# Router logits in four column tiles, one-pass job gates and later low parts in a mixture-of-experts trunk

**Profile.** How to read it: one execution, slowest core, us unless ns; L and a number is a source line. 1 busy time by engine, 2 the same in 40 slices (tenths; PEclk the granted TensorE clock), 3 DMA queues, 4 the chain that set the end, 5 groups by cost and what they waited for, 6 DMA issues and landing times. The chain is left out here.

```text
span 936.9 us, 12069 instructions
## 1 busy us (share of the span) xinstructions
PE 898.7 (96%) x4808; PEld 760.3 (81%) x4808; DVE 753.1 (80%) x842; ACT 601.9 (64%) x640; POOL 5.7 (1%) x24
## 2 busy tenths in 40 slices
PE   6999999999999999999899898899999999999997
PEld 6998888888888888888688787678888888888885
DVE  3799946889889988986776757757888988988984
ACT  5559345677777777774744634446777777777771
POOL 1000000000000000000000000000000000000000
PEclk8999988999999999999999999999999999999999
DMA  7952012499999999999374500041899999999971
GB/s 231 329 181 90 1 45 91 146 373 389 375 345 388 375 364 378 355 382 346 100 223 164 190 1 1 2 168 57 286 352 390 373 374 378 364 369 366 360 289 48
DMA packets 106224, 235.21 MB, mean 251 GB/s; under 512 B 6250, under 2 KB 15500, under 8 KB 106162
## 3 DMA queue, kind: packets, MB, share of 16 engines
q1 hardware_dynamic: 106048, 234.18, 70.1%
q10 hardware_dynamic: 114, 0.18, 0.1%
HBM read 232.25 MB, written 1.05 MB: 249 GB/s over the span
## 5 line engine op out<-in xcount | busy, mean ns | idle before, releaser
L214 DVE TENSOR_TENSOR lo<-raw,hi 128x2048 fp32r<-128x2048 f32 x218 | 498.9, 2290 | 88.9 <-ACT hi L208 85.5
L208 ACT CAST hi<-raw 128x2048 fp32r<-128x2048 f32 x218 | 417.3, 1914 | 173.1 <-PE ps L161 162.6
L159 PE MATMUL ps<-hi,moe_xg_hi 128*128 128x512 f32 x512 | 203.2, 397 | 1.8 <-PE ps L161 1.8
L161 PE MATMUL ps<-hi,moe_xg_lo 128*128 128x512 f32 x512 | 199.8, 390 | 0.0
L160 PE MATMUL ps<-lo,moe_xg_hi 128*128 128x512 f32 x512 | 199.4, 389 | 0.0
L159 PEld LDWEIGHTS ps<-hi,moe_xg_hi 128*128 128x128 f32 x512 | 96.2, 188 | 23.5 <-DVE moe_gu L920 4.2
L161 PEld LDWEIGHTS ps<-hi,moe_xg_lo 128*128 128x128 f32 x512 | 96.1, 188 | 20.6
L160 PEld LDWEIGHTS ps<-lo,moe_xg_hi 128*128 128x128 f32 x512 | 96.3, 188 | 18.9
L159 PE MATMUL ps<-hi,moe_gut_hi 128*128 128x512 f32 x256 | 99.6, 389 | 0.0
L160 PE MATMUL ps<-lo,moe_gut_hi 128*128 128x512 f32 x256 | 99.6, 389 | 0.0
L161 PE MATMUL ps<-hi,moe_gut_lo 128*128 128x512 f32 x256 | 99.6, 389 | 0.0
(11 more groups left out here) (311 smaller groups left out, 1123.6 us busy)
## 6 DMA issues: line engine op xcount, KB each, us to landing
raw<-in_moe_w SPq DMA_DIRECT2D x192, 1024.0 KB, 7.1
raw<-in_a_w_in SPq DMA_DIRECT2D x8, 1024.0 KB, 8.9
raw<-in_w_kv SPq DMA_DIRECT2D x6, 1024.0 KB, 7.6
raw<-in_a_w_out SPq DMA_DIRECT2D x4, 1024.0 KB, 7.6
raw<-in_b_w_in SPq DMA_DIRECT2D x4, 1024.0 KB, 5.2
raw<-in_b_w_out SPq DMA_DIRECT2D x4, 1024.0 KB, 5.7
h<-in_x SPq DMA_DIRECT2D x2, 512.0 KB, 6.7
out<-h SPq DMA_DIRECT2D x2, 512.0 KB, 3.7
```

What stands on the lines that cost most here:

```text
L159: pe.matmul(out, x[0], w[0], start=start, stop=False)
L161: return pe.matmul(out, x[1], w[0], start=False, stop=stop)
L208: self.nc.scalar.copy(self.M.hi[:, n % PARTS], self.M.raw[:, n % RAWS]).then_inc(self.hi, self.counted(n))
L214: eng.tensor_tensor(self.M.lo[:, x], self.M.raw[:, n % RAWS], self.M.hi[:, x], ALU.subtract).then_inc(self.lo, self.counted(n))
```

**Old kernel.**

| | us |
|---|---|
| median of 3 runs | 938.05 |
| lowest, highest | 937.98, 938.51 |
| the profiled execution, its own time | 938.66 |
| its span | 936.9 |
| TensorE matmuls busy | 898.7 (96%) |
| VectorE busy | 753.1 (80%) |
| ScalarE busy | 601.9 (64%) |

**Reference program.**

```python
def moe_ffn(h, router_w, router_bias, w1, w3, w2):      # h: 256 tokens x 1024
    hf = h.reshape(-1, d)
    scores = jax.nn.sigmoid((hf @ router_w).astype(jnp.float32))      # 256 x 16
    biased = scores + router_bias
    grp = biased.reshape(-1, N_EXPERT_GROUPS, EXPERTS_PER_GROUP)      # 4 groups of 4
    g_sel = jnp.argmax(lax.top_k(grp, TOP_K)[0].sum(-1), axis=-1)
    in_grp = (jnp.arange(N_EXPERTS) // EXPERTS_PER_GROUP)[None, :] == g_sel[:, None]
    _, top_idx = lax.top_k(jnp.where(in_grp, biased, -jnp.inf), TOP_K)
    top_w = jnp.take_along_axis(scores, top_idx, axis=-1)
    top_w = top_w / top_w.sum(-1, keepdims=True)
    gate = (jax.nn.one_hot(top_idx, N_EXPERTS) * top_w[..., None]).sum(1)
    for e in range(N_EXPERTS):                                        # D_EXPERT = 512
        y = (jax.nn.silu(hf @ w1[e]) * (hf @ w3[e])) @ w2[e]
        out = out + gate[:, e:e + 1] * y
    return out
```

**Patch.** The router logits are formed the other way round. The router weights, padded to 32 columns for each of the eight k chunks, are what TensorE holds, and the 256 tokens stream past. Chunks i and i + 4 of the order 0, 4, 1, 5, 2, 6, 3, 7 accumulate in column tile i, that is in 32 PSUM partitions. ScalarE copies the four partial sums (`logT`), and one product with a stacked identity (`stack`) for each token tile adds them and turns them back. The job gates are fp32r products with the high and low parts of the gates side by side, ten columns, and VectorE adds the two halves where ScalarE copied the result. ScalarE makes the high parts of `h` behind the scores, and VectorE the low parts behind the picks; ScalarE's split of chunk `base + 2` moves behind the counts. The 36 fillers behind the logits become 4 and 24. The constants are set up by GpSimd at the kernel's start, and the load of the router weights waits for GpSimd.

```diff
--- before.py
+++ after.py
@@ -33,6 +33,7 @@
 MOE_CHUNKS = 96
+LGROUP = 32
 CONV0, MOE0, ATT0, MOE1 = 0, 12, 108, 124
@@ -96,7 +97,8 @@
         self.stat = sb("stat", [P, 8])
-        self.rw = sb("rw", [P, KC, EXPERTS])
+        self.rw = sb("rw", [P, KC, LGROUP])
+        self.stack = sb("stack", [P, EXPERTS])
         self.rb = sb("rb", [P, EXPERTS])
@@ -139,6 +141,8 @@
         self.g4r = sb("g4r", [P, TC, EPG + 1])
+        self.g4h = sb("g4h", [P, TC, 2, EPG + 1], F32R)
+        self.logT = sb("logT", [P, SEQ])
         self.counts = sb("counts", [P, EGROUPS])
@@ -360,7 +364,8 @@
                 st.load(sp, i)
-            sp.dma_start(M.rw[:], T["router_w"].rearrange("(k p) e -> p k e", p=P)).then_inc(s_small, 16)
+            sp.wait_ge(s_pool, 4)
+            sp.dma_start(M.rw[:, :, 0:EXPERTS], T["router_w"].rearrange("(k p) e -> p k e", p=P)).then_inc(s_small, 16)
             sp.dma_start(M.rb[:], T["router_bias"].partition_broadcast(P)).then_inc(s_small, 16)
@@ -374,7 +379,11 @@
             chain(g.tensor_copy(M.identb[:], M.ident[:]))
-            pool.wait_ge(s_pool, 3)
+            chain(g.memset(M.rw[:], 0.0))
+            chain(g.memset(M.stack[:], 0.0))
+            for j in range(P // LGROUP):
+                ps = slice(LGROUP * j, LGROUP * j + EXPERTS)
+                chain(g.tensor_copy(M.stack[ps, :], M.ident[ps, ps]))
             g.memset(U[:, :, 0:TAPS - 1], 0.0).then_inc(s_const, 1)
@@ -751,24 +760,25 @@
         for c in range(TC):
-            mm = pe.matmul(M.ps[:, SPARE, j * (EPG + 1):(j + 1) * (EPG + 1)],
-                           M.pick[:, c, j * P:(j + 1) * P].bitcast(F32), M.g4r[:, c], start=(c == 0),
-                           stop=(c == TC - 1))
+            mm = pe.matmul(M.ps[:, SPARE, 2 * j * (EPG + 1):2 * (j + 1) * (EPG + 1)], M.pick[:, c, j * P:(j + 1) * P],
+                           M.g4h[:, c].rearrange("p x e -> p (x e)"), start=(c == 0), stop=(c == TC - 1))
     mm.then_inc(s.jg, 1)
...
 
-def act_job_gates(nc, act, M, X):
-    act.wait_ge(X.s.jg, 1)
-    n = X.jobs * (EPG + 1)
-    nc.scalar.copy(M.jgate[:, 0:X.jobs], M.ps[:, SPARE, 0:n].rearrange("p (j e) -> p j e", j=X.jobs)
-                   ).then_inc(X.s.jge, 1)
-    act.wait_ge(X.s.jge, 1)
+def dve_job_gates(nc, dve, M, X):
+    dve.wait_ge(X.s.jg, 1)
+    both_parts = M.ps[:, SPARE, 0:2 * X.jobs * (EPG + 1)].rearrange("p (j x e) -> p j x e", j=X.jobs, x=2)
+    nc.vector.tensor_copy(M.jgate[:, 0:X.jobs], both_parts[:, :, 0]).then_inc(X.s.jge, 1)
+    dve.wait_ge(X.s.jge, 1)
+    nc.vector.tensor_tensor(M.jgate[:, 0:X.jobs], M.jgate[:, 0:X.jobs], both_parts[:, :, 1], ALU.add
+                            ).then_inc(X.s.jge, 1)
+    dve.wait_ge(X.s.jge, 2)
 
...
     s = X.s
-    pe.wait_ge(s.jge, 1)
+    pe.wait_ge(s.jge, 2)
     if half:
@@ -881,7 +891,7 @@
             if e == 0:
-                act_job_gates(nc, act, M, X)
+                act.wait_ge(s.jge, 2)
             st.wait_used(act, X.base + i)
@@ -944,9 +954,9 @@
     s = X.s
-    s_sumsq, s_var, s_std, s_rstd, s_turned, s_hTa, s_hTd, s_logits, s_score, s_ch, s_gm, s_rank, s_counts, s_ovf = (
+    s_sumsq, s_var, s_std, s_rstd, s_turned, s_hTa, s_hTd, s_logits, s_score, s_ch, s_gm, s_rank, s_counts, s_ovf, s_parts, s_logT = (
         sem(f"{t}_{k}") for k in ("sumsq", "meansq", "std", "rstd", "h_turned", "hT_act", "hT_dve", "logits", "scores",
-                                  "chain", "groups", "ranks", "counts", "overflow"))
+                                  "chain", "groups", "ranks", "counts", "overflow", "logit_parts", "logT"))
     LOGITS, RANKS = 4, 6
@@ -1038,17 +1048,19 @@
             keep_clock(pe, M, SPARE, 16)
-            for k in range(KC):
-                if k < 4:
-                    pe.wait_ge(s_hTa, k + 1)
-                else:
-                    pe.wait_ge(s_hTd, k - 3)
-                for c in range(TC):
-                    mm = pe.matmul(M.ps[:, LOGITS + c, 0:EXPERTS], M.hT[:, k, c * P:(c + 1) * P], M.rw[:, k],
-                                   start=(k == 0), stop=(k == KC - 1))
-                    if k == KC - 1:
-                        mm.then_inc(s_logits, 1)
-            keep_clock(pe, M, SPARE, 36)
+            for i in range(KC):
+                k = 4 * (i % 2) + i // 2
+                pe.wait_ge(s_hTa if k < 4 else s_hTd, i // 2 + 1)
+                j = i % 4
+                mm = pe.matmul(M.ps[LGROUP * j:LGROUP * (j + 1), LOGITS, 0:SEQ], M.rw[:, k], M.hT[:, k],
+                               start=(i < 4), stop=(i >= 4))
+            mm.then_inc(s_parts, 1)
+            keep_clock(pe, M, SPARE, 4)
+            for c in range(TC):
+                pe.wait_ge(s_logT, c + 1)
+                pe.matmul(M.ps[:, LOGITS + 1, c * 64:c * 64 + EXPERTS], M.logT[:, c * P:(c + 1) * P], M.stack[:],
+                          start=True, stop=True).then_inc(s_logits, 1)
+            keep_clock(pe, M, SPARE, 24)
             pe.wait_ge(s_gm, 1)
@@ -1081,17 +1093,20 @@
             a.activation(M.counts[:, 0:2], M.stat[:, 6:8], ACT.Sigmoid)
-            a.copy(M.hpart[0][:, 0], M.h[:, 0]).then_inc(s.h_hi, 1)
+            act.wait_ge(s_parts, 1)
             for c in range(TC):
-                act.wait_ge(s_logits, c + 1)
-                a.activation(score[:, c], M.ps[:, LOGITS + c, 0:EXPERTS], ACT.Sigmoid, scale=M.stat[:, 6 + c:7 + c]
-                             ).then_inc(s_score, 1)
-            a.copy(M.hpart[0][:, 1], M.h[:, 1]).then_inc(s.h_hi, 1)
-            st.split_hi(act, base + PRE_HI)
+                a.copy(M.logT[:, c * P:(c + 1) * P], M.ps[:, LOGITS, c * P:(c + 1) * P]).then_inc(s_logT, 1)
+            act.wait_ge(s_logits, TC)
+            for c in range(TC):
+                a.activation(score[:, c], M.ps[:, LOGITS + 1, c * 64:c * 64 + EXPERTS], ACT.Sigmoid,
+                             scale=M.stat[:, 6 + c:7 + c]).then_inc(s_score, 1)
+            for c in range(TC):
+                a.copy(M.hpart[0][:, c], M.h[:, c]).then_inc(s.h_hi, 1)
             act.wait_ge(s_score, TC)
...
             a.copy(M.counts[:], M.ps[:, LOGITS, 64:68]).then_inc(s_counts, 1)
+            st.split_hi(act, base + PRE_HI)
             act_take_gather(nc, act, M, X)
@@ -1124,9 +1139,6 @@
             v.reciprocal(M.stat[:, 6:8], M.stat[:, 4:6]).then_inc(s_rstd, 1)
-            dve.wait_ge(s.h_hi, 1)
-            v.tensor_tensor(M.hpart[1][:, 0], M.h[:, 0], M.hpart[0][:, 0], ALU.subtract).then_inc(s.h_lo, 1)
-
@@ -1154,8 +1166,9 @@
                 v.tensor_scalar(M.pick[:, c], slots, M.pos[:, c:c + 1], None, ALU.is_equal).then_inc(s.pick, 1)
-            dve.wait_ge(s.h_hi, 2)
-            v.tensor_tensor(M.hpart[1][:, 1], M.h[:, 1], M.hpart[0][:, 1], ALU.subtract).then_inc(s.h_lo, 1)
+            for c in range(TC):
+                dve.wait_ge(s.h_hi, c + 1)
+                v.tensor_tensor(M.hpart[1][:, c], M.h[:, c], M.hpart[0][:, c], ALU.subtract).then_inc(s.h_lo, 1)
 
@@ -1184,7 +1197,8 @@
             ln(v.tensor_tensor(M.g4r[:, :, 0:EPG], w, gscale.unsqueeze(2).to_broadcast([P, TC, EPG]), ALU.mult))
-            dve.sem_inc(s.gates, 1)
+            ln(v.tensor_copy(M.g4h[:, :, 0], M.g4r[:]))
+            v.tensor_tensor(M.g4h[:, :, 1], M.g4r[:], M.g4h[:, :, 0].bitcast(F32), ALU.subtract).then_inc(s.gates, 1)
             dve.wait_ge(s_counts, 1)
@@ -1192,7 +1206,7 @@
             dve.sem_inc(s_ovf, 1)
-            dve.wait_ge(s.jge, 1)
+            dve_job_gates(nc, dve, M, X)
             dve_experts(nc, dve, M, X)
@@ -1210,7 +1224,7 @@
                     dve_take_gather(nc, dve, M, O, k)
-                dve.wait_ge(O.s.jge, 1)
+                dve_job_gates(nc, dve, M, O)
                 dve_experts(nc, dve, M, O)
```

**Outcome.** Run time went up by 0.62%.

The changed kernel takes 945.16 us (median of 7 runs, 942.16 to 948.91) against 938.51 us (median of 7, 937.23 to 941.85) for the kernel before: a ratio of 1.0062, 95% interval 1.0032 to 1.0092, so slower. 934.4 us was forecast. The profiled execution took 942.34 us, with a span of 940.6. It is one of the three fastest of the seven (942.16 to 942.34 us, mean granted clock 0.990; this is the PEclk of the earlier trace rows, a share of the full clock); the other four took 945.16 to 948.91 us at 0.981 to 0.986.

What follows compares the result with a forecast made beforehand. TensorE, busy 96% of the span, sets the end, with the serial router chain as its avoidable time. Scores 1.9, ranks 1.2 and job gates 0.8 sum to 3.9 off 938.05, about 934.2; 934.4 us predicted for imperfect overlap, range 932.2 to 937.8.

Steps and rivals of the forecast that it cites:

- The experts follow at a fixed distance from the picks: Both layers' experts: they keep their distance behind the picks, so router savings move the end, once per layer; 3.9 us summed.
- The logits in four column tiles: Router logits, each layer: 16 records, 3.6 us one after another, about 1.5 if four column tiles mostly overlap.
- ScalarE was what bound: Router scores: ScalarE is free only after table load and dummy sigmoid, at 635.68; second-layer scores start near 636.7.
- The scores earlier: Router scores after the logits: start 1.4 us earlier in the first layer, 0.5 in the second; 1.9 summed.
- the ranks: Router ranks: with 28 fillers for 36 they wait for VectorE alone, saving 0.9 us and 0.3; 1.2 summed.
- The job gates: TensorE's 1.84 us of gates: half the records save 0.9, added operations leave 0.4, twice; 0.8 summed.
- The low parts behind the picks: VectorE behind the picks: low parts move into idle time or under the gather's first half, costing nothing.
- The clock on the other side: Router into the 7 us gather: with fewer fillers the clock, 0.50 in the first layer's stretch, stays low.
- the strongest rival: Column tiles in turn plus low clock into the gather: lose 4 + 2 us, end at 940; slower by over 0.2%: 0.06.
- a forecast 3.6: Whole kernel: the forecast gain, from 938.05 to 934.4 us, after allowing for imperfect overlap in the summed 3.9.

**Why the prediction was wrong.**

The main cause of the measured loss is the placement of the tiles in SBUF. The router's larger constants moved the tiles of every stage by 576 bytes per partition, and the expert products, 512 columns each of one tile streamed past a slice of another, went from a distance of a multiple of 256 bytes to 64 bytes off it. Their starts then lie about 0.233 us apart in place of 0.227. From the first product behind the job gates to the last product of the first three jobs' scatter (441.55 us before, 442.37 after) the first layer took 272.64 us in place of 266.09, and from the same first product to the end of the kernel the second took 287.05 in place of 280.16: 6.55 and 6.89, 13.4 us lost, at a granted clock of 1.00 in both kernels. With 64 unused bytes and no other edit the kernel before took 949.80 us against 938.22, and with 192 unused bytes the changed kernel took 935.30 us against 937.91 where without them it took 945.16 against 938.51.

**"The experts follow at a fixed distance from the picks, so what the chain saves moves the end."** This is the step that failed: the time of the experts was taken as unchanged, and it grew by 13.4 us. The order of the work behind the picks was as forecast. The rows of the products gave their time for one placement, and the diff moves tiles that it does not name, by growing `rw` and adding `stack` ahead of them.

**The logits in four column tiles: 16 records would take 3.6 us in turn and about 1.5 overlapped.** They took 1.11 us in both layers with 379 ns for the median record, so they overlap. The 1.5 was the author's estimate, and no row of before shows it. ScalarE was what bound, as forecast: in the second layer the logits were done at 633.59 us, and its dummy sigmoid began at 634.17, behind a table load of 1.28 us. Against 3.6 us in turn, 1.11 is 3.2 times as fast; the 3.6 is an estimate from the 0.226 us of a full-width record.

**The scores earlier by 1.4 us in the first layer and 0.5 in the second, the ranks by 0.9 and 0.3.** Together 2.3 and 0.8 us were forecast for the two layers' ways to the gather; the traces show 2.83 and 1.22. In the first layer this is near for a reason that the forecast did not have. Its prices came from a stretch with the clock at 0.50, where the 36 fillers, products that nothing reads, took 4.00 us. With 256 unused bytes and no other edit the kernel before ran this stretch at the full clock: the fillers took 2.17 us and ended at 156.00 us, ahead of the groups at 156.29, so that having fewer of them saves nothing, and the way to the gather was 11.04 us in place of 12.84. Against that the changed kernel's 10.01 is a gain of 1.03 us; the other 1.80 are the clock's. The forecast names the low clock only as a danger for the changed kernel, and not as a cost that the kernel before pays in some executions and not in others.

**The job gates: 0.4 us each.** TensorE's part fell from 1.84 to 1.00 us. In the second layer the way from the first expert product to the first behind the gates fell from 7.14 to 6.46 us, 0.68 less although 24 of the slow products lie in it. VectorE's additional operations cost less than the forecast took off for them: the gates product began 0.24 us after the expert product ahead of it, where before it was 0.23.

**The low parts behind the picks: nothing.** As forecast: in the changed kernel both are made in 2.35 us while TensorE takes 3.91 us for the first half of the gather, which does not need them.

**The clock on the other side.** By the strongest rival, with too few fillers the clock was to stay low into the gather. No run shows that the number of fillers sets the clock: the first layer's 36 ran at 0.50 in the kernel before and at 1.00 with 256 unused bytes. In the profiled execution of the unpadded changed kernel it did not stay low: it was 1.00 in the router and in the gather of either layer. In that of the changed kernel with 192 unused bytes it fell in the second layer, and the gather's first half took 5.47 us in place of 3.91. This may be a part of why 2.6 us were left of a forecast 3.6. It is none of the 3.7 us between the two profiled executions. Of the other 3 us between the medians it may be a part: the three fastest executions of the changed kernel have a mean granted clock of 0.990 and the four slower ones 0.981 to 0.986, but no trace shows where it fell in these.

**What came back elsewhere.** In the profiled executions the changed kernel's convolution stage ended 2.24 us earlier (148.12 to 145.88). Its products of 256 columns, which stream `hnT`, had shorter records, 278 ns for 283, and with 192 unused bytes they are 283 ns again. But four kernels with the placement of the kernel before ended this stage anywhere from 146.81 to 148.12 us, so only a part of the 2.24 us is shown to be the displacement's. The way from the three jobs' scatter to the second router was 2.13 us shorter; from 455 us to that router the mean granted clock was 0.98 in place of 0.97, and how much of the 2.13 us is the clock's was not separated. The two ways from router to the first product behind the job gates saved 3.49 and 1.88 us. With the 13.4 us that the experts lost this adds up to the 3.7 us.

The traces show that the distance of the two tiles matters: the same loads and streams took 389 or 395 ns a record with nothing changed but where tiles lie. What in the memory or the engine makes the difference was not measured.

**What to carry to other kernels.**

Before a change is judged by its diff, look at what it does to the addresses of tiles it does not name: constants that grew by 576 bytes per partition cost 13.4 us in expert products that nobody edited, five times the 2.6 us that the change gains with the old placement. In this kernel it was enough to pad them to a multiple of 256 bytes per partition; placing the tiles that TensorE holds and streams ahead of everything that may grow should do the same, but was not tried. A stretch of the profile with a low granted clock is no price for a forecast before another execution shows it too: here the same router took 12.84 us in one and 11.04 in another. When a group that the change does not touch has another mean in the page, at the same clock and without waits, time the old kernel with an unused tile of the same size; one such run separates placement from work.

**What the runs showed of the hardware that was not expected.**

- Products with 128 x 128 weights and 512 streamed columns in fp32r took 389 to 390 ns a record with held and streamed tile a multiple of 256 bytes apart, 394 to 396 at 64 or 128 bytes off, and 389 to 394 at 192 off, which was seen in attention alone; starts were 0.68 us for three against 0.70. The first of the three products with `xg` reads longer, 397 ns against 401 to 402.
- With 256 streamed columns it is the other way round: the records of the convolution's first product were 283 ns at a multiple of 256 bytes, 278 at 64 off, and 281 to 282 at 128 off.
- Four column tiles of 32 columns: 16 records of 256 float32 columns in 1.11 us, 0.07 us each, against 0.226 us at full width.
- The clock's falls do not belong to one kernel. The same router instructions had a granted clock of 0.77 from 150 to 165 us in the kernel before and 1.00 with 256 unused bytes. The ten runs of the changed kernel with 192 bytes lie between 930.52 and 938.15 us, and 19 runs of the kernel before between 935.03 and 942.25, wider than the three runs that the prediction had (937.98 to 938.51).
